# Gates and mixer projections of a hybrid decoder layer in token layout

## What was changed

The three projections are turned: one gate step or pa step now takes 128 tokens (a block of hT or ogT) as the stationary operand and moves 512 weight columns, over 8 matmuls; one ps step takes 16 such matmuls, in two halves of 8 with a weight group each. So 16 gate steps become 8, 8 pa steps become 4 and 8 ps steps become 4 for each tile, each with twice the columns. VectorE's three gating operations work on 128 x 512 in place of 128 x 256, half as many, and the gated sum stays in the gate tile. A new step mT turns each chunk's sum with 8 transposes of 128 x 128 on TensorE into one bank, which ScalarE copies to the mT tile that the output projection reads. The tanh steps are still four, now by chunk and half. The SSD projection's weights are grouped by row half and 512 columns. The places of the convolution, tanh, yT, tail, gate and some other steps are new. Left out of the diff below are the same edits in pa and ps bookkeeping and the sample tile's list of steps.

```diff
-    return [[('gate', t, ci)] for ci in range(16)]
+    return [[('gate', t, c, g)] for g in range(4) for c in range(chunks(t))]
+
+
+def tanh_turns(t):
+    return [[('gtanh', t, c, h)] for h in range(2) for c in range(chunks(t))]
 
 
 def tail_turns(t):
-    turns = [[('pa', t, co)] for co in range(8)]
-    turns += [[('ps', t, co)] for co in range(8)]
+    turns = [[('pa', t, c, h)] for h in range(2) for c in range(chunks(t))]
+    turns += [[('ps', t, c, h, kk) for kk in range(2)] for h in range(2) for c in range(chunks(t))]
+    turns += [[('mT', t, c)] for c in range(chunks(t))]
     return turns + [[('wo', t, g, c)] for c in range(chunks(t)) for g in range(2)]
...
-    out = place(xbc_turns(t), t, 0.032, 0.299)
+    out = place(xbc_turns(t), t, 0.037, 0.268)
     if t:
-        out += place([[('yT', t - 1, 1, i)] for i in range(4)], t, 0.051, 0.162)
-        out += place([[('gtanh', t - 1, i)] for i in range(4)], t, 0.094, 0.172)
+        out += place([[('yT', t - 1, 1, i)] for i in range(4)], t, 0.078, 0.162)
+        out += place(tanh_turns(t - 1), t, 0.059, 0.196)
...
-            out += place(z[0:4] + tail[0:4] + z[4:8] + tail[4:8] + z[8:12], t, 0.042, 0.34)
-            out += place(tail[8:16], t, 0.35, 0.53)
-            out += place(tail[16:], t, 0.56, 0.612)
+            out += place(z[0:4] + tail[0:2] + z[4:8] + tail[2:4] + z[8:12], t, 0.018, 0.34)
+            out += place(tail[4:8], t, 0.35, 0.53)
+            out += place(tail[8:9], t, 0.532, 0.532)
+            out += place(tail[9:10], t, 0.56, 0.56)
+            out += place(tail[10:], t, 0.56, 0.664)
...
-    out += place(ssd[0:1], t, 0.3, 0.3)
-    out += place(ssd[1:2], t, 0.206, 0.206)
-    out += place(ssd[2:6], t, 0.364, 0.37)
+    out += place(ssd[0:1], t, 0.291, 0.291)
+    out += place(ssd[1:2], t, 0.118, 0.118)
+    out += place(ssd[2:6], t, 0.375, 0.364)
     out += place(ssd[6:7], t, 0.38, 0.38)
-    out += place(ssd[7:8], t, 0.279, 0.279)
+    out += place(ssd[7:8], t, 0.327, 0.327)
     out += place(ssd[8:9], t, 0.388, 0.388)
-    out += place(ssd[9:], t, 0.39, 0.996)
+    out += place(ssd[9:], t, 0.392, 0.996)
     out += place(qk_turns(t), t, 0.34, 0.459)
     out += place(attn_turns(t), t, 0.469, 0.98)
-    out += place(gate_turns(t), t, 0.661, 0.937)
+    out += place(gate_turns(t), t, 0.653, 0.942)
...
-    for c, p in enumerate((0.74, 0.76)[:chunks(t + 1)]):
+    for c, p in enumerate((0.746, 0.76)[:chunks(t + 1)]):
...
-    for c, p in enumerate((0.761, 0.799)[:chunks(t + 1)]):
+    for c, p in enumerate((0.782, 0.788)[:chunks(t + 1)]):
...
-        for turn, p in zip(vdt, (0.814, 0.847, 0.883, 0.91, 0.866, 0.905, 0.916, 1.0, 0.971)):
+        for turn, p in zip(vdt, (0.814, 0.847, 0.884, 0.942, 0.878, 0.907, 0.916, 1.0, 0.971)):
...
+    if k == 'ps':
+        return [s[0:4]] if s[4] == 0 else []
...
-        gT = sb("gT", [128, 16, NT])
+        gt = sb("gt", [128, NCH, 2048])
...
-        t2 = [sb("t2_%d" % i, [128, NT], F32) for i in range(2)]
+        t2 = sb("t2", [128, 512], F32)
...
-                wend[s[1], g_] = slot[s]
+                wend[s[1], g_] = slot[s[0:4] if s[0] == 'ps' else s]
...
-                elif k in ('zaS', 'gate'):
+                elif k == 'gate':
+                    _, _, c, g = s
+                    bk, b, u = bank(s)
+                    ws, wu = wuse(t, G_GA + g)
+                    pe.wait_ge(ld_w[ws], 16 * wu)
+                    open_bank(u, b)
+                    for kc in range(8):
+                        i = T.matmul(bk[:, 0:512], lhsT=hT[t % 2][:, kc, c * 128:(c + 1) * 128], rhs=wbuf[ws][:, kc, :], start=(kc == 0), stop=(kc == 7))
+                    i.then_inc(full[b], 1)
...
-                    _, yb_, yu = bank(('yT', t, nch - 1, 3))
+                    _, _, c, h, kk = s
+                    bk, b, u = bank(s[0:4])
+                    ws, wu = wuse(t, G_PS + 2 * h + kk)
+                    _, yb_, yu = bank(('yT', t, c, 3))
                     pe.wait_ge(free[yb_], fcount[yb_, yu])
                     pe.wait_ge(ld_w[ws], 16 * wu)
-                    open_bank(u, b)
-                    for kc in range(16):
-                        i = T.matmul(bk[:, 0:n], lhsT=wps[ws][:, kc, co % 2 * 128:(co % 2 + 1) * 128], rhs=ynT[:, kc, 0:n], start=(kc == 0), stop=(kc == 15))
+                    if kk == 0:
+                        open_bank(u, b)
+                    for kc in range(8):
+                        i = T.matmul(bk[:, 0:512], lhsT=ynT[:, 8 * kk + kc, c * 128:(c + 1) * 128], rhs=wbuf[ws][:, kc, :], start=(kk == 0 and kc == 0), stop=(kk == 1 and kc == 7))
+                    if kk == 1:
+                        i.then_inc(full[b], 1)
+                elif k == 'mT':
+                    c = s[2]
+                    bk, b, u = bank(s)
+                    pe.wait_ge(s_ps, n_ps(t, c, 1) + 1)
+                    open_bank(u, b)
+                    bkb = bk[:].bitcast(BF16)
+                    for j in range(8):
+                        i = T.transpose(bkb[:, j * 128:(j + 1) * 128], gt[:, c, j * 128:(j + 1) * 128], ident)
                     i.then_inc(full[b], 1)
                 elif k == 'wo':
                     _, _, g, c = s
                     bk, b, u = bank(s)
                     ws, wu = wuse(t, G_WO + g)
                     pe.wait_ge(ld_w[ws], 16 * wu)
-                    pe.wait_ge(s_ps, t * 8 + 8)
+                    _, mb, mu = bank(('mT', t, c))
+                    pe.wait_ge(free[mb], fcount[mb, mu])
                     open_bank(u, b)
                     for kc in range(8):
...
                     bk, b, u = bank(s)
                     act.wait_ge(full[b], u)
                     if t:
-                        _, pb, pu = bank(('ps', t - 1, 7))
-                        act.wait_ge(free[pb], fcount[pb, pu])
-                    A.activation(out=gT[:, ci, 0:n], in_=bk[:, 0:n], func=AF.Copy).then_inc(free[b], 1)
+                        _, mb, mu = bank(('mT', t - 1, c))
+                        act.wait_ge(full[mb], mu)
+                    A.activation(out=gt[:, c, g * 512:(g + 1) * 512], in_=bk[:, 0:512], func=AF.Copy).then_inc(free[b], 1)
                 elif k == 'gtanh':
-                    q = s[2]
-                    for ci in range(4 * q, 4 * q + 4):
-                        _, b, u = bank(('gate', t, ci))
+                    _, _, c, h = s
+                    for g in (2 * h, 2 * h + 1):
+                        _, b, u = bank(('gate', t, c, g))
                         act.wait_ge(free[b], fcount[b, u])
-                    A.activation(out=gT[:, 4 * q:4 * q + 4, 0:n], in_=gT[:, 4 * q:4 * q + 4, 0:n], func=AF.Tanh, scale=0.5).then_inc(s_gt, 1)
+                    A.activation(out=gt[:, c, h * 1024:(h + 1) * 1024], in_=gt[:, c, h * 1024:(h + 1) * 1024], func=AF.Tanh, scale=0.5).then_inc(s_gt, 1)
+                elif k == 'mT':
+                    c = s[2]
+                    bk, b, u = bank(s)
+                    act.wait_ge(full[b], u)
+                    if t == SMP:
+                        act.wait_ge(st_u[2], 16 * 8)
+                    A.activation(out=mT[:, :, c * 128:(c + 1) * 128], in_=bk[:].bitcast(BF16).rearrange("p (a l) -> p a l", a=8), func=AF.Copy).then_inc(free[b], 1)
...
+                    _, _, c, h = s
...
+                    m = gt[:, c, h * 512:(h + 1) * 512]
                     dve.wait_ge(full[b], u)
-                    dve.wait_ge(s_gt, 4 * t + co // 4 + 1)
-                    if t == SMP:
-                        dve.wait_ge(st_u[2], 16 * 8)
-                    V.scalar_tensor_tensor(out=mT[:, co, 0:n], in0=gT[:, co, 0:n], scalar=1.0, in1=bk[:, 0:n], op0=ALU.add, op1=ALU.mult).then_inc(free[b], 1)
+                    dve.wait_ge(s_gt, 4 * t + c + 1)
+                    V.scalar_tensor_tensor(out=m, in0=m, scalar=1.0, in1=bk[:, 0:512], op0=ALU.add, op1=ALU.mult).then_inc(free[b], 1)
...
+                    if s[4] == 1:
+                        _, _, c, h, _ = s
+                        bk, b, u = bank(s[0:4])
+                        m = gt[:, c, h * 512:(h + 1) * 512]
+                        dve.wait_ge(full[b], u)
+                        dve.wait_ge(s_gt, 4 * t + nch + c + 1)
+                        if n_ps(t, c, h):
+                            dve.wait_ge(s_ps, n_ps(t, c, h))
+                        V.scalar_tensor_tensor(out=t2[:], in0=gt[:, c, 1024 + h * 512:1536 + h * 512], scalar=1.0, in1=bk[:, 0:512], op0=ALU.add, op1=ALU.mult).then_inc(free[b], 1)
+                        dve.wait_ge(free[b], fcount[b, u])
+                        _, pb, pu = bank(('pa', t, c, h))
+                        dve.wait_ge(free[pb], fcount[pb, pu])
+                        V.tensor_tensor(out=m, in0=t2[:], in1=m, op=ALU.add).then_inc(s_ps, 1)
...
-    for g in range(4):
-        groups.append(_grp(w_ssd, 16, g * 256, 256).reshape(128, 8, 512))
+    groups += [_grp(w_ssd[kk * 1024:(kk + 1) * 1024], 8, h * 512) for h in range(2) for kk in range(2)]
```

(55 more changed lines are left out.)

## The computation

```python
h = rms_norm(x, norm_w)                                  # D_MODEL = 1024
q, k, v, z_a, z_s, xbc, dt_raw, g = split(h @ w_in)      # one combined projection, 9760 columns
o_a = window_attention(q, k, v, sinks)                   # 16 heads of 64, window 128
xs, B, C = split(silu(causal_conv(xbc)))                 # 3072 channels, width 4
y = ssd_scan(xs, softplus(dt_raw), A, B, C) + D_skip*xs  # 32 heads, 4 groups, chunk 128
o_s = group_rms_norm(y * silu(z_s)) * ssd_norm_w         # 2048 wide
p_a = (o_a * silu(z_a)) @ w_attn_proj                    # 1024 -> 1024
p_s = o_s @ w_ssd_proj                                   # 2048 -> 1024
g_a, g_s = split(g)                                      # the gates, 1024 each
merged = sigmoid(g_a) * p_a + sigmoid(g_s) * p_s
y = x + merged @ w_out                                   # 1024 -> 1024
```

## Baseline

| | before |
|---|---|
| time, median of 3 runs (lowest to highest) | 2895.48 us (2894.33 to 2899.17) |
| profiled execution, time and span | 2911.33 us, span 2909.2 us on the slowest core |
| cores of the profiled execution | 2876.9 to 2909.2 us, granted clock 0.912 to 0.920 |
| PE busy | 2341.0 us (80%) |
| DVE busy | 2078.8 us (71%) |
| ACT busy | 1526.5 us (52%) |
| POOL busy | 324.2 us (11%) |
| chain that ended last | PE 38%, DMA 23%, DVE 23%, issue 10%, ACT 4% |
| ACT eviction of a gate step, 128x256 (L1146) | x272, 374 ns each |
| ACT eviction of a z step in token layout, 128x512 (L1028) | x132, 589 ns each |
| period of a tile: start of the same z_attn matmuls (L684) in the chain, one tile to the next | 151.6 us (1072.76 to 1224.32 us) |

### Its profile

The page is one execution under the profiler, slowest core; times in us unless marked ns, Lnnn a source line. Parts: engine busy times, 40 slices in busy tenths (PEclk is TensorE's granted clock), DMA queues, the critical chain, the costliest instruction groups (busy, mean ns, idle before and its releaser), DMA issues.

```text
span 2909.2 us, 63688 instructions; the slowest of 8 cores (2876.9 to 2909.2 us)
## 1 busy us (share of the span) xinstructions
PE 2341.0 (80%) x19460; PEld 1605.9 (55%) x19730; DVE 2078.8 (71%) x4601; ACT 1526.5 (52%) x3533; POOL 324.2 (11%) x587
## 2 busy tenths in 40 slices
PE   2457779898999898998999989999999899664334
PEld 1225556565666566666575656666666666432224
DVE  3337568888888888787887878888888878533435
ACT  2235446565656565655566656565666565431101
POOL 1001001010101010101010101010101010023220
PEclk9778899999999999999999999999999999785556
DMA  8767878567656665555666666665656555499886
GB/s 155 159 157 196 236 191 293 207 226 228 232 189 232 218 230 189 210 201 200 222 217 211 213 217 220 204 228 203 227 194 232 182 205 206 139 300 186 168 172 192
DMA packets 192159, 602.92 MB, mean 207 GB/s; under 512 B 36836, under 2 KB 113636, under 8 KB 131720
## 3 DMA queue, kind: packets, MB, share of 16 engines
q0 software_dynamic: 95840, 502.91, 55.5%
q1 hardware_dynamic: 95992, 95.94, 10.6%
HBM read 572.32 MB, written 70.39 MB: 221 GB/s over the span
## 4 chain that ended last, share of the span: by engine, by line
PE 38%; DMA 23%; DVE 23%; issue 10%; ACT 4%; DVEq 1%; SPq 1%; POOL 1%; ACTq 0%; another core or an unknown queue 0%; POOLq 0%
PE bank L601 16%; DMA wbf<-wbuf 10%; PE bank L693 6%; PE bank L666 3%; PE bank L684 3%; PE bank L855 3%; DMA sss<-hT 2%; DVE yt L1458 2%; DVE S L1475 2%; DVE Pt L1383 2%; DVE yt L1453 2%; DMA sss<-mT 2%; DMA sss<-xin 2%; DMA sss<-Sb 1%; DVE o L1395 1%
## 5 line engine op out<-in xcount | busy, mean ns | idle before, releaser
L601 PE MATMUL bank<-hT,wbuf 128*128 128x259 bf16 (+2 forms) x5504 | 720.1, 280 | 62.6 <-DVE k L1264 32.1
L1374 DVE SCALAR_TENSOR_TENSOR acc<-bank,prm_sb,acc 128x256 f32<-128x256 f32 x1152 | 539.0, 481 | 180.0 <-ACT acc L1038 96.3
L601 PEld LDWEIGHTS bank<-hT,wbuf 128*128 128x128 bf16 x5504 | 530.7, 101 | 192.0 <-issue 79.4
L1595 POOL DMA_DIRECT2D wbuf<-wbf x416 | 221.2, 532 | 2112.7 <-PE bank L601 987.8
L693 PE MATMUL bank<-wbuf,hT 128*128 128x512 bf16 x992 | 242.5, 383 | 30.0 <-DMA wbuf<-wall 20.1
L855 PE MATMUL bank<-ynT,wbuf 128*128 128x256 bf16 (+1 forms) x2176 | 253.3, 270 | 4.9 <-DMA wbuf<-wall 4.9
L1054 ACT ACTIVATE xbcT<-acc,prm_sb 128x256 bf16<-128x256 f32 (+1 forms) x408 | 203.3, 498 | 102.9 <-DVE acc L1374 100.4
L1038 ACT ACTIVATE acc<-bank,prm_sb 128x256 f32<-128x256 f32 x384 | 179.0, 470 | 116.8 <-PE bank L601 114.0
L855 PEld LDWEIGHTS bank<-ynT,wbuf 128*128 128x128 bf16 x2176 | 204.2, 98 | 46.0 <-issue 10.0
L1081 ACT ACTIVATE Pt<-bank 128x512 bf16<-128x512 f32 x248 | 134.6, 597 | 129.7 <-PE bank L722 129.6
L1117 ACT ACTIVATE Eb<-bank 128x512 bf16<-128x512 f32 x264 | 152.5, 604 | 60.9 <-PE bank L790 56.7
(11 more groups left out here) (235 smaller groups left out, 4347.5 us busy)
## 6 DMA issues: line engine op xcount, KB each, us to landing
wbuf<-wbf POOLq DMA_DIRECT2D x416, 1024.0 KB, 7.0
xin<-xp SPq DMA_DIRECT2D x64, 512.0 KB, 9.1
wbuf<-wall POOLq DMA_DIRECT2D x26, 1024.0 KB, 10.2
wbf<-wbuf POOLq DMA_DIRECT2D x26, 1024.0 KB, 11.7
yp<-sttr SPq DMA_DIRECT2D x64, 256.0 KB
Sb<-sssm SPq DMA_DIRECT2D x8, 512.0 KB, 7.1
hT<-sssm SPq DMA_DIRECT2D x8, 512.0 KB, 6.1
mT<-sssm SPq DMA_DIRECT2D x8, 512.0 KB, 5.2
```

What stands on the lines that cost most here:

```text
L601: i = T.matmul(bk[:, 0:n], lhsT=wbuf[ws][:, kc, cj * 128:(cj + 1) * 128], rhs=src[:, kc, 0:n], start=(kc == 0), stop=(kc == 7))
L1374: V.scalar_tensor_tensor(out=a, in0=src, scalar=w, in1=a, op0=ALU.mult, op1=ALU.add).then_inc(s_taps, 1)
L1595: G.dma_start(out=wbuf[w][:], in_=wbf[g] if t else wall[g]).then_inc(ld_w[w], 16)
```

## Measured

Run time stayed within half a per cent, up by 0.5%.

The change made the kernel slower by half a per cent: 2911.97 us (median of 7 runs, 2903.3 to 2918.49) against 2896.54 us for the kernel before (7 runs, 2894.33 to 2899.17), a ratio of 1.005 (95% interval 1.0035 to 1.0065). Measured again on another chip the ratio was 1.0035 (1.0018 to 1.0052). The runs also spread more, over 15 us where the kernel before spread over 5. In some executions of every kernel the cores of one die had a lower granted clock (down to 0.78, against 0.92) and took some per cent longer; all ratios and means here leave them out.

What follows compares the result with a forecast made beforehand. TensorE and VectorE were taken to bound the kernel in turn. With TensorE about even, two thirds of VectorE's 1.8 us saved for each of 16 tiles gave 19 us and a time of 2876 us, range 2845 to 2908.

Steps and rivals of the forecast that it cites:

- TensorE comes out about even: Gate, pa and ps steps of a tile: 35.6 us before, 34.6 us after plus at most 1.2 us of transposes.
- VectorE saves 1.8 us for each tile: VectorE's gating: 24 operations of about 415 ns become 12 of about 684 ns, 10.0 us against 8.2 us.
- ScalarE does 0.8 us more for each tile, on an engine with room: Gate evictions fall from 6.0 to 4.7 us; two copies of about 1.0 us come on top.
- Two thirds of VectorE's saving reach the end: Over 16 tiles, some two thirds of VectorE's 1.8 us for each tile count, giving 19 us.
- Fewer steps mean fewer waits for a bank, and the order of the steps costs nothing: Half as many steps were to mean fewer waits for a bank; no size given, and no cost for order.
- The rival that was named, coarser steps: Late in the tile, steps hold TensorE 1.73 us, not 0.90; 1.5 us lost for each tile, 2920 us; slower 0.22.

## Afterwards

### Why the prediction was wrong

The prediction was 2876 us with a range of 2845 to 2908 us, and a chance of 0.68 for faster. Measured were 2911.97 us.

- **TensorE comes out about even: right, with one row misread.** It was put at 35.6 us of matmuls for each tile before, against 34.6 us plus at most 1.2 us of transposes after. After the change 8 matmuls of 512 columns took 1.73 us and a transpose 77 ns, as taken. The 0.90 us for 8 matmuls of 256 columns, though, came from a convolution step that moves 259 columns; by the SSD projection's 1.75 us for 16 of 256 the old steps hold 35.0 us. On the cores whose matmul records are whole, TensorE was busy for 2362.9 to 2375.4 us before and 2365.3 to 2369.1 us after. The Trainium skill, in "TensorE: Matmul & The Clock Gate", section "Back-to-back issue gap", gives N/2.4 + 2.5 ns as the gap of an isolated matmul of N columns, an estimate of 109 ns for 256 columns and 216 ns for 512. The trace agrees, with 109 ns (1.75 us over 16) and 216 ns (1.73 us over 8), here in dense runs. By that estimate doubling the columns saves about 1% for the same work; the trace has 1.75 us for 16 of 256 columns against 1.73 us for 8 of 512. The same section of the Trainium skill puts the sustained spacing at 512 columns at about 131 ns; that the trace does not bear out, the dense steps here run at 216 ns, and the measurement decides. The Trainium skill's "Perfetto Trace Analysis", section "Matmuls", says that larger matmuls are more efficient; from 256 to 512 columns in dense runs this kernel got 35.0 to 34.6 us for each tile out of it.
- **VectorE saves 1.8 us for each tile: right as a sum of durations, too high as busy time.** The 24 operations of 410 to 426 ns became 12 of 677 to 692 ns. But VectorE's busy time fell by 18 us (mean of eight cores) and not by the 29 us forecast for 16 tiles. Instructions that follow each other closely on VectorE overlap in the trace, one starting 0.09 us before the last has ended, and fewer instructions overlap less: the summed durations of all of them fell by 37 us (2242.7 to 2206.1), the overlap from 164 to 146 us.
- **ScalarE does 0.8 us more for each tile, on an engine with room: without effect.** The two new copies took 1.06 us each, and its busy time fell from 1526.5 to 1519.6 us.
- **Two thirds of VectorE's saving reach the end: mis-sized.** This carried the whole forecast gain of 19 us. With about as much VectorE work taken from the kernel before (1.6 us for each tile, in the last gating addition) and nothing else changed, the ratio was 0.9965: 10 us for 26 us saved, four tenths. With that share the new form's saving would be worth 7 to 12 us.
- **Fewer steps mean fewer waits for a bank, and the order of the steps costs nothing: the step that failed.** The sum had no term for TensorE's waits; half as many steps were to bring them down, at no price named. In 15 prompt tiles TensorE waited 195 times and 204.0 us, where it had waited 152 times and 189.8 us (mean of eight cores). With the new form put in the old places the ratio to the kernel before was 1.0108 (1.0075 to 1.0141) and the waits were 221.4 us. With the old form put in the new places it was 1.018 (1.0161 to 1.02). New form and new places together gave 1.005 and 1.0035. So the form costs 1.1% in the places made for the old form and is worth 1.3 to 1.4% in the new ones, and the new places give the new form back 0.6 to 0.7%. Each of these is as large as the forecast gain of 0.7%, or larger.
- **The rival that was named, coarser steps, was under-weighted.** It was to cost 1.5 us for each tile and had, in effect, the 0.22 given to a slower kernel. In the old places the new form cost 20.0 us over 15 prompt tiles, 1.3 us for each. The waits did not stand where the rival had them: the output projection waited for nothing but its weights, 3.1 us in 15 tiles, and the largest new wait was an SSD projection step's in the middle of the tile, behind the reading of the query's bank (24.1 us, where it was no wait of that step before).

**The main cause.** The kernel's engines walk one fixed order, and the new form made TensorE wait more in it than the form saved. In the old places TensorE's waits over 15 prompt tiles rose from 189.8 to 221.4 us, while its own time fell by only 11.6 us. The new places took part of that back, to 204.0 us, with TensorE's own time 10 us below that of the kernel before. In the stretch between the last two query projections the waits rose from 39.4 to 48.9 us. That is 24 us more of waiting than before, and more than was saved elsewhere, as the times show: on one chip the mean of the eight cores' spans rose by 9.2 us and the slowest core's time by 10 us. Which waits grew depends on both form and places. The waits for the normalized x (35.5 to 56.8 us) belong to the new places: they are 37.8 us in the new form with the old places and 50.1 us in the old form with the new ones. Those for the decay block (0.2 to 10.0 us) and the normalized query (6.4 to 12.8 us) belong to the new form: in the old places they are 13.3 and 11.9 us. Those for the split decay sums (0.7 to 13.7 us) need both: 4.9 us in the old places, none in the old form. And in the old places TensorE waited 25.5 us for VectorE to read the query's banks (10.1 us in the kernel before), which the new places had brought to 1.2 us.

**Two late loads of x are a part of the loss.** The output projection placed up to 0.664 of a tile, not 0.612, holds the x tiles longer, and ScalarE waited 3.6 to 16.0 us on each core for the next x load, against at most 1.3 us before. In the sample tile the load of x for a residual fell behind a chain of stores on SyncE's queue, so that on one core TensorE stood for 13.4 us at a stretch. With both undone TensorE's wait for the residual's bank in the stretch between the last two query projections fell from 16.3 to 6.5 us, and ScalarE's wait for x fell to zero in one profiled execution and to at most 5.3 us in another, but the ratio only went from 1.005 to 1.0014 on different chips and from 1.0035 to 1.0026 on one chip. There the mean of the eight cores' spans fell by 3.4 us, of the 9.2 us by which the change had raised it. The sample tile's load is the clearer of the two: with that alone put right the mean was 2885.0 us, with both 2885.6 us, on one chip. The late output projection by itself, in the old form, gave a ratio of 1.0035 (1.0018 to 1.0051), but there 23 us of new waits were for a bank that the output's own addition had still to read, and only 3 us for the normalized x.

**What stays open.** Which of the other new waits could be had back by better places was not tried, nor which property of the new form raises them, the longer steps or the longer chain behind them. Nor do the runs settle how much the place of the output projection costs the new form.

### What to carry to other kernels

Where all engines follow one placed order, a change of tile shape is also a change of order: price the durations, then give the waits a term of their own, and look for what each moved step is the last reader of, and which load or store queue it stands in. Test form and places crosswise, old form in new places and new form in old, before either is credited or blamed. An engine that was 82% busy (VectorE, 1556 to 1560 of 1900 us in the prompt tiles before) beside one that was 92 to 93% busy (TensorE, 1748 to 1776 us) passed on only a share of what it saved, here about four tenths.

### What the runs showed of the hardware

The pause in the sample tile cost more than itself: TensorE worked at about half its pace for some us behind it. The kernel after, core 0, in the 20 us around it (length, busy TensorE, weight loads, VectorE, ScalarE, GpSimd, then clock, DMA share and GB/s):

```profile
2545.00:2565.00 20.00, 6.56 (x37) 3.42 (x37) 1.29 (x2) 2.65 (x5) 2.07 (x4) 0.68 0.97 338
```

The granted clock was 0.68 on average in this stretch, in which TensorE stood for 13.4 us, so part of it ran at 1.2 GHz and not 2.4. TensorE was busy again from 2563.25 us, and the next 5 us, all of them busy, still had 0.58:

```profile
2565.00:2570.00 5.00, 5.00 (x21) 2.18 (x20) 3.30 (x4) 2.06 (x3) 0.53 (x1) 0.58 0.57 208
```

In that stretch eight matmuls of 512 columns took 3.62 us, where eight of the same line took 1.89 us in the prompt tiles (timeline of core 0: start, length, what):

```profile
1024.76 1.89 PE L704 MATMUL bank<-wbuf,hT 128*128 128x512 bf16 x8
...
2564.06 3.62 PE L704 MATMUL bank<-wbuf,hT 128*128 128x512 bf16 x8
```

The kernel before, in its own 16 us around the same x load, had 1.00:

```profile
2556.00:2572.00 16.00, 12.21 (x71) 5.88 (x68) 5.01 (x14) 5.06 (x15) 2.65 (x5) 1.00 0.99 304
```
